# GpSimd instead of VectorE makes the low parts of seven more expert panels in each layer

**Profile.** The page is one execution under the profiler, slowest core; times in us unless marked ns, Lnnn a source line. Parts: engine busy times, 40 slices in busy tenths (PEclk is TensorE's granted clock), DMA queues, the critical chain, the costliest instruction groups (busy, mean ns, idle before and its releaser), DMA issues.

```text
span 2696.0 us, 45339 instructions
## 1 busy us (share of the span) xinstructions
PE 2622.4 (97%) x18436; PEld 2389.5 (89%) x18436; DVE 1705.6 (63%) x2680; ACT 1349.2 (50%) x1633; POOL 171.3 (6%) x112
## 2 busy tenths in 40 slices
PE   8999999999999999999999999989999999999997
PEld 7879888698888999999999888978999999999886
DVE  5756457575455899655555666576899655555665
ACT  4455443564364569644444443444579644444442
POOL 0200000200001500000000000002400000000000
PEclk9999999999999999999999999999999999999999
DMA  6325553255535346766565675524446756656672
GB/s 239 116 106 211 198 213 117 80 205 197 196 114 195 142 172 235 281 219 225 211 219 211 240 266 185 192 86 151 141 180 244 281 214 223 217 212 223 221 277 81
DMA packets 74989, 521.28 MB, mean 193 GB/s; under 512 B 8336, under 2 KB 8608, under 8 KB 18656
## 3 DMA queue, kind: packets, MB, share of 16 engines
q1 hardware_dynamic: 58576, 424.70, 44.1%
q10 hardware_dynamic: 6064, 51.15, 4.7%
q0 software_dynamic: 10208, 43.45, 4.6%
HBM read 479.43 MB, written 39.85 MB: 193 GB/s over the span
## 4 chain that ended last, share of the span: by engine, by line
PE 87%; DVE 9%; ACT 2%; issue 1%; DMA 1%; ACTq 0%; DVEq 0%
PE lin L1605 17%; PE lin L1607 17%; PE lin L1606 17%; PE m L1605 9%; PE m L1606 9%; PE m L1607 9%; PE m L2145 4%; DVE lo L971 1%; PE lin L1783 1%; PE m L1724 1%; PE m L1745 1%; PE m L2124 0%; PE m L1824 0%; DVE x L1204 0%; PE m L2044 0%
## 5 line engine op out<-in xcount | busy, mean ns | idle before, releaser
L971 DVE TENSOR_TENSOR lo<-raw,hi 128x2048 fp32r<-128x2048 f32 x357 | 816.2, 2291 | 634.5 <-ACT hi L471 633.3
L471 ACT ACTIVATE hi<-raw 128x2048 fp32r<-128x2048 f32 x403 | 770.0, 1913 | 474.7 <-PE m L1607 334.3
L1605 PE MATMUL lin<-xh,hi 128*128 128x256 f32 x3376 | 955.8, 283 | 17.2 <-DVE lo L971 10.0
L1606 PE MATMUL lin<-xl,hi 128*128 128x256 f32 x3376 | 936.4, 277 | 0.0
L1607 PE MATMUL lin<-xh,lo 128*128 128x256 f32 x3376 | 936.1, 277 | 0.0
L1605 PEld LDWEIGHTS lin<-xh,hi 128*128 128x128 f32 x3376 | 637.0, 189 | 25.7 <-DVE lo L971 11.2
L1606 PEld LDWEIGHTS lin<-xl,hi 128*128 128x128 f32 x3376 | 637.4, 189 | 3.7 <-issue 1.0
L1607 PEld LDWEIGHTS lin<-xh,lo 128*128 128x128 f32 x3376 | 636.7, 189 | 0.0
L1605 PE MATMUL m<-hi,ah 128*128 128x512 f32 x1024 | 398.8, 389 | 0.0
L1606 PE MATMUL m<-lo,ah 128*128 128x512 f32 x1024 | 398.8, 389 | 0.0
L1607 PE MATMUL m<-hi,al 128*128 128x512 f32 x1024 | 398.6, 389 | 0.0
(11 more groups left out here) (353 smaller groups left out, 2851.6 us busy)
## 6 DMA issues: line engine op xcount, KB each, us to landing
raw<-stream SPq DMA_DIRECT2D x403, 1024.0 KB, 4.8
gate_table<-stg ACTq DMA_DIRECT2D x16, 2048.0 KB, 10.7
g<-gate_table POOLq DMA_DIRECT2D x32, 1024.0 KB, 8.4
rows<-rows ACTq DMA_DIRECT2D x4, 1024.0 KB, 7.6
memh<-mem_turned_scratch POOLq DMA_DIRECT2D x3, 1024.0 KB, 5.1
meml<-mem_turned_scratch POOLq DMA_DIRECT2D x3, 1024.0 KB, 8.3
dg<-taps ACTq DMA_DIRECT2D x2, 1408.0 KB, 6.3
dg<-taps ACTq DMA_DIRECT2D x2, 1152.0 KB, 9.4
```

Of the source, the lines that this page charges most:

```text
L471: act.activation(HI[i % SLOTS][:], RAW[:, i % SLOTS, :], ACT.Copy).then_inc(hi_ready, 1)
L971: dve.tensor_tensor(low_part(i), RAW[:, i % SLOTS, :], HI[i % SLOTS][:].bitcast(F32), ALU.subtract).then_inc(lo_ready, 1)
L1605: pe.matmul(out_, ah, bh, start=first, stop=False, **kw)
L1606: pe.matmul(out_, ah, bl, start=False, stop=False, **kw)
```

**Starting point.**

| what | before |
|---|---|
| time, median of 3 runs | 2697.54 us (2697.17 to 2698.33) |
| the profiled execution | 2697.84 us, span 2696.0 us |
| TensorE busy (PE) | 2622.4 us, 97% |
| VectorE busy (DVE) | 1705.6 us, 63% |
| ScalarE busy (ACT) | 1349.2 us, 50% |
| GpSimd busy (POOL) | 171.3 us, 6% |
| one `lo` on VectorE, 128x2048 (L971) | 2291 ns mean, 357 of them |
| one `lo` on GpSimd, 128x2048 (L1575) | 4604 ns mean, 22 of them |
| one `hi` on ScalarE (L471) | 1913 ns mean |
| f32 VectorE product of 128x512, at 109.84 us, no GpSimd operation beside it | 0.69 us |
| `lo` within the selection of the first expert layer, from 944.24 to 977.84 us | 6, and a seventh right behind it |
| granted TensorE clock, 943 to 960 us | 0.90; 1.00 in the 13 us before and the 25 us after |

**Computes.**

```python
q = (xt @ w_q).reshape(T, PEER_HEADS, 2, PEER_HALF)
s = jnp.einsum("thpe,pne->thpn", q, sub_keys)
top_s, top_i = lax.top_k(s, PEER_TOPK)                       # 16 of 128, two sides, 8 heads
cand = (top_s[:, :, 0, :, None] + top_s[:, :, 1, None, :])   # sums of pairs
best_s, best_j = lax.top_k(cand.reshape(...), PEER_TOPK)
idx_a = jnp.take_along_axis(top_i[:, :, 0], best_j // PEER_TOPK, axis=-1)
idx_b = jnp.take_along_axis(top_i[:, :, 1], best_j % PEER_TOPK, axis=-1)
gate = jax.nn.softmax(best_s, axis=-1)
...
h = jnp.einsum("td,thkd->thk", xb, u[eb])
a = jax.nn.gelu(h, approximate=False) * gb
out = jnp.einsum("thk,thkd->td", a, v[eb])
```

**Change tried.** GpSimd's loop of low parts now runs up to `d0 + 12` instead of `d0 + 5`: 18 panels a layer instead of 11. VectorE's seven calls among and behind the steps of the selection are gone, and so is its wait ahead of them; before its first own panel (`d0 + 13`, in two halves) it now waits until GpSimd's last is counted.

```diff
-POOL_LO = 6
+POOL_LO = TABLE_AT + 1          # TABLE_AT = 12
...
                 v.step(dve.tensor_tensor(GX[:], BS[:], ...), sem("gx_shifted"))
-                dve.wait_ge(lo_ready, d0 + POOL_LO)
-                nxt[0] = d0 + POOL_LO
-                lo_to(d0 + POOL_LO + 1)
...
-                lo_to(d0 + POOL_LO + 2)
                 for side in range(2):
...
                     v.step(dve.tensor_tensor(EQ[:], EQ[:], TFX[:, side], ALU.mult))
-                    lo_to(d0 + POOL_LO + (3 if side == 0 else 6))
...
-                    if side == 0:
-                        lo_to(d0 + POOL_LO + 4)
...
-                lo_to(d0 + TABLE_AT + 1)
                 dve.wait_ge(sem("pf_ready"), l + 1)
...
                     if c == 0:
+                        if i == d0 + POOL_LO:
+                            dve.wait_ge(lo_ready, i)
                         dve.wait_ge(hi_ready, i + 1)
```

**Forecast.** TensorE was taken to bound the kernel. A selection 6.7 us later plus 1 us of clock, given as 7.5 us a layer, 15 us in all on 2697.5 us, made 2712 us, range 2693 to 2718 us.

**Outcome.** Run time went up by 0.72%.

The changed kernel takes 2717.11 us (median; 2716.69 to 2718.32) against 2697.36 us before: a ratio of 1.0072, 95% interval 1.0059 to 1.0085. It is slower, as forecast; the time lies inside the range of 2693 to 2718 us.

The account below looks back on a forecast made before the run.

Parts of the forecast that it names:

- Main cause: Behind the top-16 stages: VectorE and GpSimd do not run side by side, so the selection is ready 6.7 us later.
- GpSimd gets in after each VectorE operation: Selection, after 944 us: GpSimd's rest of panel 8 and panels 9 to 12 delay it to 984.5 us.
- The opposite way: Selection: VectorE's chain keeps GpSimd out, TensorE does not wait, 2682 us; chance of faster 0.15.
- The lost time in the selection: VectorE's steps behind the top-16 stages: 2.2 + 4 x 4.5 us added to 964.3 us, ready at 984.5 us.
- The gain: TensorE, not stopped at panel 6, is through panel 10 at 970.0 us: 7.9 us a layer.
- The clock after the stop: TensorE after standing some 14 us for the selection: a lower clock adds 1 us a layer.
- the two terms as written, 6.7 and 1: Per layer: selection ready 6.7 us later, plus 1 us for the clock; the prediction gave 7.5 us.

**Why the prediction was right.**

**Main cause: right.** GpSimd's low parts and VectorE's short steps behind the top-16 stages do not run side by side, so the low parts that GpSimd makes there add nearly their whole length to the selection (VectorE's top 16, lookup of the indices and softmax, whose result TensorE needs behind panel 10). TensorE then waits for it 14.6 us a layer instead of 0.6, and the kernel takes 2717.1 us instead of 2697.4. Shown: with the same order of work and GpSimd's last five low parts cut to an eighth of the columns, the wait is gone and the kernel takes 2681.9 us instead of 2717.1; VectorE's busy time in the changed kernel is 40.3 us above what 14 low parts fewer would leave, some 20 us a layer. The Trainium skill has this in "SBUF — State Buffer", section "Who interferes with whom": an instruction of VectorE with two inputs in SBUF contends with a GpSimd instruction that reads SBUF, and the loser blocks for all of the other's instruction. The traces agree: products of 0.42 us took 4.85 us beside low parts of 4.6 us. Two inputs are not the whole condition: the four integer steps with one input each took 5.21 us together instead of 0.89.

**GpSimd gets in after each VectorE operation: right.** Three low parts in a row took 14.27 us, and one VectorE product ended just behind each of them. The opposite way, VectorE's chain keeping GpSimd out for 2682 us, was not seen with full low parts.

**The lost time in the selection: right.** Predicted were 2.2 + 4 x 4.5 = 20.2 us of stretching; the five groups of VectorE steps that were stretched, from 949 to 973 us, lost 20.0 us. The selection was ready at 990.1 us, or 984.6 us less the 5.5 us by which this trace runs later already (below); 984.5 us had been predicted. The loss fell on the short f32 and integer steps, not on the large bf16 ones: GpSimd was through with panel 12 at 972.5 us, ahead of those.

**The gain: nearly right.** The prediction had TensorE reach the selection 7.9 us a layer sooner, since panel 6 no longer waits. Less those 5.5 us, ScalarE reads the product of panel 10 at 970.1 us (975.62 in the trace) instead of 977.47, which is 7.4 us sooner.

**The clock after the stop: too small.** One us was put down for it. The first 4 us behind the stop show it in the window view of the kernel after (stretch, length, busy times of TensorE, its loads, VectorE, ScalarE and GpSimd, granted clock):

```profile
990.00:994.00 4.00, 3.78 (x20) 3.81 (x21) 1.33 (x5) 2.13 (x6) 0.00 (x0) 0.55 0.00 0
```

The clock was at 0.50, the lower of its two levels (1.2 and 2.4 GHz), in the 4 us ahead of this stretch and at 1.00 from 994 us on. At 0.55 of full speed TensorE lost about 4 x 0.45 = 1.8 us; the short stop of 3.7 us in the kernel before had been followed by a clock of 0.66 from 947 to 951 us, which went with that stop and is part of the gain. So a layer pays about -7.4 + (14.6 - 0.6) + 1.8 = 8.4 us. The starts of ScalarE's high parts confirm it: by the times of the kernel before, the changed kernel stands 5.5 us behind at 802 us, 0.8 us ahead at 971 us, when TensorE nears the selection, and 13.8 us behind at 991 us. That is 8.3 us; in the second layer it goes from 12.4 to 20.5 us, 8.1 us. Two layers make 16.4 us. Predicted were 7.5 us a layer (the two terms as written, 6.7 and 1, add up to 7.7).

**What the sum did not hold.** 5.4 us of the 20.5 us in this trace were lost before the expert layer began, where the program is the same. ScalarE's high parts start 0.7 us later than before at 458 us, 3.8 us later at 526 us and 5.4 us later at 808 us, and between these times the granted clock fell at other moments or for longer. One such stretch, in the window view of the kernel before and of the kernel after:

```profile
472.00:476.00 4.00, 4.00 (x24) 3.58 (x23) 3.83 (x8) 3.87 (x9) 0.00 (x0) 1.00 0.00 0
```

```profile
472.00:476.00 4.00, 4.00 (x11) 2.62 (x12) 3.54 (x9) 3.90 (x11) 0.52 (x1) 0.65 0.00 0
```

The new order of panels does not bring this by itself: with GpSimd's operations cut short the order is the same, and that trace is 0.2 us behind at 808 us, with a clock of 1.00 in this stretch. But both traces of the changed kernel are 5.4 us behind there. It is likely that the change has no part in this, but it is not shown. By the times any such part is small: the unchanged kernel's own executions lie between 2693.0 and 2703.5 us, and the mean of the ten of the changed kernel, 2716.5 us, is 18.0 us above the mean of 28 of the kernel before, 2698.5 us. Of these 18.0 us the two layers explain 16.4; the rest is smaller than the spread of one kernel. The forecast of 2712 us held nothing of the kind, and the measured 2717.11 us lies only 0.9 us inside its range: the mechanism was right, but that the range held was in part luck. What makes the clock fall in one execution and not in another was not tried.

**The parts of the change are of opposite sign.** With GpSimd's share ended at panel 8, where its operations lie beside the top-16 stages but for the end of the last, the kernel took 2691.3 us, 0.28% less than before. The steps of the top-16 stages are not stretched: eight MAX8 took 1.52 us beside a low part in the kernel after and 1.51 us without one in the kernel before. What the low parts of the four panels behind them add, 17.5 of the 20.0 us a layer, turns the gain into a loss. Why those steps are spared was not tried.

**What to carry to other kernels.**

An engine with idle time is not free to take work if the engine that is to be relieved cannot run beside it. Look in the trace of before for steps of one engine that last far longer than usual and end just behind the other's operation. Where the moved operations would run beside steps of that kind, count their whole length against the chain; move only what falls beside instructions that are not stretched. And price a stop of TensorE with the lower clock that follows it.

**What the runs showed of the hardware that was not expected.**

- Busy time can be waiting: VectorE's blocked steps are shown as busy, 4.85 us for 0.42 us of work, so its busy time rose by 8.2 us while its work fell by 32.1 us, and the chain of waits names VectorE, not GpSimd.
- A GpSimd fill that lay all but wholly within a bf16 product of two SBUF operands slowed neither (1.82 and 2.29 us), but a step with one operand beside a fill took 1.87 us instead of 0.29. The same section of the Trainium skill says that GpSimd instructions that only write do not contend with two-input ones, while VectorE's two-port modes, which steps like that one (`tensor_scalar`) can enter, contend with GpSimd; these rows agree with it, though none shows the mode of a step.
- The same program on one core took 2693.0 to 2703.5 us over 28 executions, and in two traces of the changed kernel the granted clock from 112 to 116 us was 0.62 in one and 1.00 in the other.
